# The last 768 inner columns of each expert: weights stationary in column tiles, their eight steps placed singly

## The chip, the cores and the metric

The kernel runs on one NeuronCore of a Trainium2 chip. The metric is device microseconds of one execution, median of several. TensorE multiplies, VectorE (DVE), ScalarE (ACT) and GpSimd (POOL) do the rest, SyncE (SP) issues most DMAs; SBUF is the working memory, PSUM the eight banks into which TensorE writes.

## The reference

One layer of a trunk: a token mixer (attention and Fourier mixing) and then an expert-choice feed-forward, in float32. The change touches only the second. For 512 latent tokens and 128 context tokens (routed apart) each of 16 experts takes its top tokens, 64 latent and 16 context rows, 80 in all:

```python
aff = softmax(einsum('td,de->te', xt, w_router)); cap = 2 * T // 16
g, idx = top_k(aff.T, cap)
xe = xt[idx]                                            # D = 1024
hid = silu(einsum('ecd,edf->ecf', xe, w_gate)) * einsum('ecd,edf->ecf', xe, w_up)   # F = 2816
ye = einsum('ecf,efd->ecd', hid, w_down) * g[..., None]
out = zeros.at[idx].add(ye)
```

Per expert this reads 3 x 1024 x 2816 floats of weights, 34.6 MB, and uses each once for 80 rows.

## The kernel before, in words

The experts are one long stretch after the token mixer. Each expert is a list of steps, `parts(e)`: F is cut in three groups of 1024, 1024 and 768 inner columns (`GW` = 256, 256, 192 for each of four column tiles). A gate/up step, ("gu", G, k), multiplies one block of 128 rows of D with all gate and up columns of group G; there are 8 for each group. A down step, ("d", G, c), multiplies two blocks of 128 inner columns with w_down; groups have 4, 4 and 3 of them. `ORDER` sets the sequence on TensorE: gu0, gu1, d0, gu2, d1, d2; 35 steps. All matmuls here go through one helper, line 997, and use TensorE as four column tiles of 32 columns: in each gate/up step the 96 padded token columns are the stationary operand (three groups of 32) and the weights move past, 512 columns at a time (384 in group 2). One float32 matmul is recorded as two weight loads and two matmuls.

After gu of a group ACT takes SiLU of the gate half (L1833), DVE multiplies by the up half (L2429, `gated`) and transposes the product in 32 x 32 blocks (L2436, `turned`), since the result has tokens on partitions; the down steps use that as stationary operand with w_down moving.

The weights come by SP in pairs of steps (`PAIR_W`, 17 pairs for each expert), 2 MB each (1.5 MB in gu2), into a ring of `RS` = 8 slots; the last down step has a 1 MB block of its own (`last_block`, two buffers). Before pair n is issued SP waits on the semaphore `w_used` for the second step of pair n - 8. `used_up` and `FREE` are counts of the same semaphore, by the place of a step in the order. POOL gathers the rows of expert e + 2 and scatters the results.

The last expert has a tail of its own. ACT, after its SiLU of group 1, issues loads of the summed result into `fin` tiles (L1875): four of them where the ring's slots have a free end, and the fifth, together with `gg_c` (L1879), after `FREE[0]`, the last step of d0. Then it squares the tiles (`tokens_square`, L1866), two before the last SiLU and three after; POOL makes the rstd, DVE finishes each tile (L2473, L2475; `finish`), copies halves of the gains (L2486) and then takes the last expert's context rows (L2517). There the down steps of group 2 do all context matmuls first and the latents after.

Of the kernel before, what the change touches and what calls it, by code (L numbers as in the profile page):

```python
# [136 lines left out]
def gate_up_blocks(w_gate, w_up):  # L137

    both = np.stack([np.asarray(w_gate)[0], np.asarray(w_up)[0]]).reshape(2, E_, KD, P, FF)
    wide = both[..., 0:2048].reshape(2, E_, KD, P, 2, 4, 256).transpose(1, 4, 2, 3, 5, 0, 6)  # L140
    rest = both[..., 2048:].reshape(2, E_, KD, P, 4, 192).transpose(1, 2, 3, 4, 0, 5)
    return side_by_side(wide.reshape(E_, 2 * KD, P, 2048)), side_by_side(rest.reshape(E_, KD, P, 1536))


def down_blocks(w_down):


    w, blocks, r = np.asarray(w_down)[0], [], 0
    for n in GW:
        blocks.append(w[:, r:r + 4 * n].reshape(E_, 4, n // 32, 32, D).transpose(0, 2, 1, 3, 4).reshape(E_, n // 32, P, D))  # L150
        r += 4 * n
    blocks = side_by_side(np.concatenate(blocks, 1))
    return side_by_side(blocks[:, 0:NF // 2 - 1]), np.ascontiguousarray(blocks[:, NF // 2 - 1])
# [42 lines left out]
def program(nc, a, o):  # L196
# [5 lines left out]
    with ExitStack() as ctx:  # L202
# [116 lines left out]
        hid = at("hid", E0 + 14336, [P, 3, 256])  # L319
        hidT = [at(f"hidT{i}", E0 + 17408 + i * 3072, [P, 3, GW[i]]) for i in range(NGRP)]  # L320
        yr = at("yr", E0 + 4096, [P, D])
# [281 lines left out]
        def number(e):  # L603
            return e[0] + e[1]
# [9 lines left out]

        ORDER = (("gu", 0), ("gu", 1), ("d", 0), ("gu", 2), ("d", 1), ("d", 2))

        def parts(e):
            return [(kind, e, G, k) for kind, G in ORDER for k in (range(KD) if kind == "gu" else range(0, GD[G], 2))]

# [12 lines left out]
        for e_ in range(E_):  # L632
            for kind_, G_ in ORDER:
                same = [x for x in parts(e_) if (x[0], x[2]) == (kind_, G_) and x != last_of(e_)]
                PAIR_W += [(same[i], same[i + 1]) for i in range(0, len(same), 2)]
        assert len(PAIR_W) == PAIRS * E_
# [358 lines left out]
        def _(pe):  # L995
# [404 lines left out]

            def gate_up(e, G):

                n = 2 * GW[G]
                for k in range(KD):
                    if k == 0 and G == 0:
                        pe.wait_ge(x_add, val(e, 2, 3))
                    if k == 0 and G == 2:
                        pe.wait_ge(hid_ready, val(e, NGRP, 1))
                    elif k == 0 and not is_first(e):
                        pe.wait_ge(hid_ready, val(e, NGRP, 0 if G == 0 else -1))  # L1410
                    w = arrived(("gu", number(e), G, k))
                    for g in range(3):
                        for x in range(4):
                            last = mm(ps[32 * x:32 * x + 32, group_bank(G) + g, 0:n], xeT[:, k, 32 * g:32 * g + 32],
                                      w[:, x * n:(x + 1) * n], k == 0, k == KD - 1)
                    last.then_inc(w_used, 1)

            def down(e, G):  # L1420

                pe.wait_ge(hidT_ready, val(e, NGRP, G + 1))
                if G == 0 and not is_first(e):
                    pe.wait_ge(yr_ready, val(e, 2, 0))
                def latents(c, w):
                    first, last_ = G == 0 and c == 0, G == 2 and c == GD[G] - 2
                    for i in range(2):
                        for x in range(4):
                            h0 = i * D + x // 2 * 512
                            last = mm(ps[32 * x:32 * x + 32, 3, :], hidT[G][:, x % 2, 32 * (c + i):32 * (c + i) + 32],  # L1430
                                      w[:, h0:h0 + 512], first and i == 0, last_ and i == 1)
                    return last

                def context(c, w):
                    first, last_ = G == 0 and c == 0, G == 2 and c == GD[G] - 2
                    for x in range(4):
                        last = mm(ps[32 * x:32 * x + 32, 4, :], hidT[G][:, 2, 32 * (c + x // 2):32 * (c + x // 2) + 32],
                                  w[:, x * 512:x * 512 + 512], first, last_)
                    return last

                blocks = range(0, GD[G], 2)

                if is_last(e) and G == 2:
                    for c in blocks:
                        last = context(c, arrived(("d", number(e), G, c)))
                    last.then_inc(ctx_summed, 1)
                    for c in blocks:
                        latents(c, weights(("d", number(e), G, c))).then_inc(w_used, 1)
                else:
                    for c in blocks:  # L1450
                        w = arrived(("d", number(e), G, c))
                        latents(c, w)
                        context(c, w).then_inc(w_used, 1)

# [47 lines left out]
            def multiply_expert(e):  # L1502

                if is_first(e):
                    first_gate_up()
                else:
                    gate_up(e, 0)
                    gate_up(e, 1)
                down(e, 0)
                gate_up(e, 2)  # L1510
                down(e, 1)
                down(e, 2)

# [4 lines left out]
        def _(act):  # L1518
# [308 lines left out]
            def silu(e, G):  # L1827

                act.wait_ge(w_used, used_up("gu", e, G))
                if G > 0 or not is_first(e):  # L1830
                    act.wait_ge(hid_ready, val(e, NGRP, G))
                b = group_bank(G)
                act.activation(sil[:, :, 0:GW[G]], ps[:, b:b + 3, 0:GW[G]], ACT.Silu).then_inc(sil_ready, 1)  # L1833

# [45 lines left out]
            act.wait_ge(xs_ready, E_)  # L1880
            for i in range(2):
                tokens_square(i)
            silu(last, 2)
            for i in range(2, NT):
                tokens_square(i)
# [11 lines left out]
        def _(dve):  # L1897
# [525 lines left out]
            def gated(e, G):  # L2423

                dve.wait_ge(sil_ready, val(e, NGRP, G + 1))
                if G > 0 or not is_first(e):
                    dve.wait_ge(hidT_ready, val(e, NGRP, G))
                n, b = GW[G], group_bank(G)
                dve.tensor_tensor(hid[:, :, 0:n], sil[:, :, 0:n], ps[:, b:b + 3, n:2 * n], ALU.mult).then_inc(hid_ready, 1)  # L2429
# [20 lines left out]
            def expert_vector(e):  # L2450
# [7 lines left out]
                gated(e, 2)  # L2458
                turned(e, 2)
                if not is_last(e):  # L2460
# [27 lines left out]

            for i in range(2):
                finish(i)  # L2490
            gated(last, 2)
            turned(last, 2)
            for i in range(2, NT):
                finish(i)
# [75 lines left out]
```

## Time and profile before

| | |
|---|---|
| median of 3 runs | 1908.02 us (1907.75 to 1909.06) |
| the profiled execution, its span | 1909.65 us, 1907.8 us |
| PE busy in the span | 1877.1 us (98%) |
| weight loads on PE busy | 886.7 us (46%) |
| DVE, ACT, POOL busy | 28%, 16%, 7% |
| HBM read | 625.83 MB |

The span is cut into 40 slices on the page. From the 13th on, which is the experts' stretch, both PE and DMA show 9 in nearly every slice, and PEclk shows 9 throughout. A busy PE is not PE at its peak; what one set of matmuls takes has to be read from their spacing. Weight loads (PEld) run beside matmuls.

### The profile page before, as it was taken

How to read it: one execution, taken by the hardware profiler on the slowest of the kernel's cores; microseconds unless marked ns; L12 is line 12 of the kernel's file. 1: busy time of each engine (PE TensorE's matmuls, PEld its weight loads, DVE VectorE, ACT ScalarE, POOL GpSimd, SP SyncE). 2: the span in 40 equal slices, each digit the busy share in tenths (PEclk: the TensorE clock that was granted, in tenths of full speed). 3: DMA queues.
4: the chain of work that ended last, by engine and by line, in shares of the span. 5: the costliest groups of instructions: out<-in, count | busy, mean ns of one | idle time of the engine just before them, and what ended most of it. 6: DMA issues, size and time to landing. Idle time of an engine off the chain costs nothing.

```text
span 1907.8 us, 36676 instructions
## 1 busy us (share of the span) xinstructions
PE 1877.1 (98%) x16685; PEld 886.7 (46%) x16685; DVE 533.9 (28%) x971; ACT 298.3 (16%) x544; POOL 139.0 (7%) x222
## 2 busy tenths in 40 slices
PE   6999999999999999999999999999999999999998
PEld 3999888889833333333333333333333333333332
DVE  2687466656461110101101110111101010110114
ACT  4322345543310000000000000000000000000001
POOL 2000000000211010101000010101000010100003
PEclk9999999999999999999999999999999999999999
DMA  8744111123489999999999999999999999999996
GB/s 352 306 159 162 60 48 47 64 97 123 174 346 421 421 425 419 418 426 418 426 419 424 421 423 421 417 416 419 416 419 422 409 418 420 418 418 418 418 409 257
DMA packets 63011, 644.66 MB, mean 338 GB/s; under 512 B 7536, under 2 KB 10112, under 8 KB 22416
## 3 DMA queue, kind: packets, MB, share of 16 engines
q1 hardware_dynamic: 55392, 618.38, 78.0%
q0 software_dynamic: 6608, 20.85, 3.4%
q8 instruction: 131, 2.15, 0.4%
q10 hardware_dynamic: 864, 3.15, 0.4%
q14 instruction: 16, 0.13, 0.0%
HBM read 625.83 MB, written 16.52 MB: 337 GB/s over the span
## 4 chain that ended last, share of the span: by engine, by line
PE 93%; DMA 3%; DVE 2%; POOL 1%; issue 0%; ACT 0%; SPq 0%; POOLq 0%; DVEq 0%; ACTq 0%
PE ps L997 91%; DMA ring<-in_w_gu 1%; DMA fin<-ysum_dram 1%; PE ps L1178 1%; DVE m_dump L1992 1%; DMA m_half<-in_w_mod_rows 0%; DMA x<-in_x_sample 0%; PE ps L1005 0%; PE ps L1100 0%; DVE in_lo L1968 0%; DVE Gs L2053 0%; PE ps L1307 0%; PE ps L1201 0%; POOL rsx L844 0%; DMA xe<-xn_dram,idx_g 0%
## 5 line engine op out<-in xcount | busy, mean ns | idle before, releaser
L997 PE MATMUL ps<-ring,xeT 128*32 128x512 f32 (+1 forms) x9216 | 914.2, 557 | 1.7 <-DVE xeT L2332 1.3
L997 PEld LDWEIGHTS ps<-ring,xeT 128*32 128x32 f32 x9216 | 297.3, 110 | 610.9 <-issue 607.0
L997 PE MATMUL ps<-ring,hidT 128*32 128x512 f32 x3840 | 418.0, 592 | 0.0
L2429 DVE TENSOR_TENSOR hid<-sil,ps 128x768 f32<-128x768 f32 (+1 forms) x48 | 42.6, 887 | 896.8 <-ACT sil L1833 896.8
L997 PEld LDWEIGHTS ps<-ring,hidT 128*32 128x32 f32 x3840 | 124.2, 110 | 284.4 <-issue 284.4
L1833 ACT ACTIVATE sil<-ps 128x768 f32<-128x768 f32 (+1 forms) x48 | 36.3, 757 | 954.9 <-PE ps L997 954.3
L997 PE MATMUL ps<-hT_hi,gq_hi 128*128 128x320 f32 x256 | 86.6, 338 | 0.0
L997 PE MATMUL ps<-in_hi,hT_hi 128*128 128x384 f32 x240 | 82.3, 343 | 0.2 <-DVE in_lo L1968 0.2
L997 PE MATMUL ps<-in_lo,hT_hi 128*128 128x384 f32 x240 | 80.5, 336 | 0.0
L997 PE MATMUL ps<-in_hi,hT_lo 128*128 128x384 f32 x240 | 80.4, 335 | 0.0
L997 PE MATMUL ps<-hT_hi,gq_lo 128*128 128x320 f32 x256 | 79.2, 309 | 0.0
L997 PE MATMUL ps<-hT_lo,gq_hi 128*128 128x320 f32 x256 | 79.0, 309 | 0.0
L925 POOL COPY idx_g<-idxT 128x1 int32 x42 | 13.7, 367 | 855.5 <-DVE xs L2411 855.5
L2442 DVE COPY yb<-ps 16x512 f32<-16x512 f32 x15 | 10.4, 696 | 190.8 <-PE ps L997 190.8
L1840 ACT ACTIVATE yr<-ps,gA 64x512 f32<-64x512 f32 x30 | 20.5, 683 | 262.2 <-PE ps L997 262.0
L1992 DVE CUSTOM_DVE_ANT_0 m_dump<-m_half,sil_row 128x1024 f32<-128x1024 f32 x48 | 58.7, 1223 | 3.2 <-DMA m_half<-in_w_mod_rows 1.7
L2075 DVE TENSOR_REDUCE negm<-ps 128x1 f32<-128x640 f32 (+1 forms) x60 | 40.2, 712 | 37.9 <-PE ps L997 37.5
L1678 ACT ACTIVATE pr<-ps,negm 128x640 f32<-128x640 f32 (+1 forms) x60 | 42.0, 705 | 53.2 <-DVE negm L2075 53.2
L997 PEld LDWEIGHTS ps<-hT_hi,gq_hi 128*128 128x128 f32 x256 | 48.2, 188 | 2.8
L876 POOL DMA_INDIRECT xe<-xn_dram,idx_g x48 | 46.6, 971 | 37.9 <-POOL idx_g L925 11.1
L997 PEld LDWEIGHTS ps<-hT_lo,gq_hi 128*128 128x128 f32 x256 | 48.4, 189 | 0.2
L997 PEld LDWEIGHTS ps<-hT_hi,gq_lo 128*128 128x128 f32 x256 | 48.1, 188 | 0.0
(278 smaller groups left out, 1513.4 us busy)
## 6 DMA issues: line engine op xcount, KB each, us to landing
ring<-in_w_gu SPq DMA_DIRECT2D x128, 2048.0 KB, 24.8
ring<-in_w_dn SPq DMA_DIRECT2D x80, 2048.0 KB, 19.1
ring<-in_w_gu_rest SPq DMA_DIRECT2D x64, 1536.0 KB, 20.2
last_block<-in_w_dn_last SPq DMA_DIRECT2D x16, 1024.0 KB, 20.4
m_half<-in_w_mod_rows SPq DMA_DIRECT2D x12, 1024.0 KB, 5.6
in_slab<-in_w_in_blocks SPq DMA_DIRECT2D x6, 1536.0 KB, 6.5
gq<-in_w_gates SPq DMA_DIRECT2D x16, 512.0 KB, 3.4
slab<-in_w_mod_blocks SPq DMA_DIRECT2D x3, 2048.0 KB, 16.4
```

The source lines that it names most:

```text
L876: pool.indirect_dma_start(xe[:, g, :], None, rows, bass.IndirectOffsetOnAxis(ap=idx_g[g][:, :], axis=0)).then_inc(done, 16)
L925: pool.tensor_copy(idx_g[g][:, :], idxT[:, g, bass.ds(e + 2, 1)]).then_inc(idxg_set, 1)
L997: return pe.matmul(out, lhsT, rhs, start=first, stop=last, **kw)
L1178: last = pe.transpose(ps[:, 4, n * P:(n + 1) * P], pr[2 * (i % 2) + 1][:, j * P:(j + 1) * P], ident)
L1678: act.activation(pr[2 * (i % 2) + c][:, 0:w], ps[:, 2 * c:2 * c + 2, :].rearrange("p b n -> p (b n)")[:, 0:w], ACT.Exp, bias=negm[:, n:n + ...
L1833: act.activation(sil[:, :, 0:GW[G]], ps[:, b:b + 3, 0:GW[G]], ACT.Silu).then_inc(sil_ready, 1)
L1840: last = act.activation(yr[0:CL, 512 * n:512 * n + 512], ps[CL * n:CL * n + CL, 3, :], ACT.Copy, scale=gA[CL * n:CL * n + CL, bass.ds(numb ...
L1992: dve.tensor_tensor_reduce(m_dump[:, :], m_half[h % 2][:, b % 2, :], sil_row[:, c, :], 1.0, 0.0, ALU.mult, ALU.add, modT[:, 4 * NMB + b, c ...
L2075: dve.tensor_reduce(negm[:, n:n + 1], ps[:, 2 * c:2 * c + 2, :].rearrange("p b n -> p (b n)")[:, 0:w], AXX, ALU.max, negate=True).then_inc ...
L2429: dve.tensor_tensor(hid[:, :, 0:n], sil[:, :, 0:n], ps[:, b:b + 3, n:2 * n], ALU.mult).then_inc(hid_ready, 1)
L2442: dve.tensor_copy(yb[CL:CT, :], ps[CL + 32:CT + 32, 4, :]).then_inc(yb_high, 1)
```

## The change

For group 2 the operands of gate/up change places. 32 columns of the weights become stationary in each of the four column tiles, and the 80 token columns (no longer 96) move: 2 halves (gate, up) x 6 blocks of 128 inner columns x 4 tiles = 48 matmuls of 80 columns in a step, where there were 12 of 384. The result has inner columns on partitions and tokens on the free axis, in banks 0 (gate) and 1 (up), so it goes to the down steps without a transpose; SiLU and product shrink from 576 to 480 columns, and the context rows of d2 from 32 to 16 columns. The layouts of the weights on the host follow.

The order of the steps is now written by letters: g = gu0, 1 = gu1, u = gu2, 0 = d0, 9 = d1, 8 = d2. Fourteen experts have `WOVEN`, the first and the last `APART`. The pairs are sorted by their first step, except in the last expert, which keeps the order by groups. The last expert squares and finishes three tiles, not two, ahead of its last SiLU and product.

```diff
-    rest = both[..., 2048:].reshape(2, E_, KD, P, 4, 192).transpose(1, 2, 3, 4, 0, 5)
+    rest = both[..., 2048:].transpose(1, 2, 3, 0, 4)
...
-        ORDER = (("gu", 0), ("gu", 1), ("d", 0), ("gu", 2), ("d", 1), ("d", 2))
+        STAGES = (("gu", 0), ("gu", 1), ("d", 0), ("gu", 2), ("d", 1), ("d", 2))
+        WOVEN = "gggggggg111u11u11u10u00u09u9u9u9888"
+        APART = "gggggggg11111111u0u0u0u0u9u9u9u9888"
...
+            turns = APART if e in (0, E_ - 1) else WOVEN
+            return [(LETTERS[c][0], e, LETTERS[c][1], next(steps[LETTERS[c]])) for c in turns]
...
+            PAIR_W += pairs if e_ == E_ - 1 else sorted(pairs, key=lambda pair: place[pair[0]])
...
+            def gate_up_turned(e, k):
+                if k == 0:
+                    pe.wait_ge(hid_ready, val(e, NGRP, 1))
+                w = arrived(("gu", number(e), 2, k))
+                for half in range(2):
+                    for f in range(GD[2]):
+                        for x in range(4):
+                            c0 = half * GD[2] * P + f * P + 32 * x
+                            last = mm(ps[32 * x:32 * x + 32, half, f * CT:(f + 1) * CT], w[:, c0:c0 + 32], xeT[:, k, 0:CT],
+                                      k == 0 and f == 0, k == KD - 1 and f == GD[2] - 1)
+                last.then_inc(w_used, 1)
+            def inner(G, b, g):
+                if G == 2:
+                    return hid2[:, b, 32 * g:min(32 * g + 32, CT)]
+                return hidT[G][:, g, 32 * b:32 * b + 32]
...
+                if c == 0 and G == 2:
+                    pe.wait_ge(hid_ready, val(e, NGRP, 3))
...
+                if G == 2:
+                    up = ps[:, 1, 0:GD[2] * CT].rearrange("p (f t) -> p f t", f=GD[2])
+                    dve.tensor_tensor(hid2[:, :, :], sil2[:, :, :], up, ALU.mult).then_inc(hid_ready, 1)
+                    return
...
                 gated(e, 2)
-                turned(e, 2)
...
-            for i in range(2):
+            for i in range(3):
                 tokens_square(i)
             silu(last, 2)
-            for i in range(2, NT):
+            for i in range(3, NT):
                 tokens_square(i)
```

## Rows read from the trace of the kernel before

**Rows 1.** Windows: busy us (x instructions) of PE, PEld, DVE, ACT, POOL, PEclk, DMA, GB/s.

```profile
1150.00:1200.00 50.00, 50.00 (x516) 16.55 (x512) 3.87 (x4) 1.62 (x2) 0.00 (x0) 1.00 1.01 427
1750.00:1800.00 50.00, 50.00 (x520) 16.66 (x516) 7.29 (x9) 1.73 (x3) 0.00 (x0) 1.00 1.00 419
```

**Rows 2.** Waits of PE: the only one on a transfer (us in total, times, longest).

```profile
PE ps L997 <- DMA ring<-in_w_gu: 0.4, 1, 0.4
```

**Rows 3.** Groups of PE by form, whole span: the experts' matmuls (busy us, mean ns).

```profile
L997 PE MATMUL ps<-ring,xeT 128*32 128x512 f32 x6144 | 663.6, 592 | 1.7 <-DVE xeT L2332 1.3 <-DMA ring<-in_w_gu 0.4
L997 PE MATMUL ps<-ring,hidT 128*32 128x512 f32 x3840 | 418.0, 592 | 0.0
L997 PE MATMUL ps<-ring,xeT 128*32 128x384 f32 x3072 | 250.6, 486 | 0.0
```

**Rows 4.** Timeline of PE, start and length: gu2 and the d1, d2 ring steps behind it.

```profile
1014.97 15.66 PE L997 MATMUL ps<-ring,xeT 128*32 128x384 f32 x192
1030.45 15.63 PE L997 MATMUL ps<-ring,hidT 128*32 128x512 f32 x144
```

**Rows 5.** Timeline of PE at 526.6 us: 32-column weights, 2 moving columns.

```profile
526.60 0.26 PE L997 MATMUL ps<-row_numbers,onehot 128*32 128x2 bf16 x16
526.84 0.20 PE L997 MATMUL ps<-row_numbers 128*32 128x2 bf16 x4
```

**Rows 6.** Timeline of PEld: float32 loads of 128 columns, each before 128 moving columns.

```profile
225.53 0.74 PEld L997 LDWEIGHTS ps<-vr,aT 128*128 128x128 f32 x6
```

**Rows 7.** DMA queues: packets, MB, share; the first of 650 to 1680, second whole span.

```profile
q1 hardware_dynamic: 31808, 422.60, 97.2%
...
q8 instruction: 131, 2.15, 0.4%
```

**Rows 8.** One pair's issue and its landing (last number), twelve experts apart.

```profile
755.05 0.33 SPq L810 DMA_DIRECT2D ring<-in_w_dn  x1
ring<-in_w_dn SPq DMA_DIRECT2D x1, 2048.0 KB, 19.0
...
1775.11 0.33 SPq L810 DMA_DIRECT2D ring<-in_w_dn  x1
ring<-in_w_dn SPq DMA_DIRECT2D x1, 2048.0 KB, 16.1
```

**Rows 9.** The last expert: weight issues and landings, the loads on ACT's queue (q10).

```profile
1854.97 0.33 SPq L810 DMA_DIRECT2D ring<-in_w_dn  x1
ring<-in_w_dn SPq DMA_DIRECT2D x1, 2048.0 KB, 18.0
1860.49 0.43 SPq L781 DMA_DIRECT2D last_block<-in_w_dn_last  x1
last_block<-in_w_dn_last SPq DMA_DIRECT2D x1, 1024.0 KB, 24.2
1855.04 10.56 ACTq L1875 DMA_DIRECT2D fin<-ysum_dram  x5
gg_c<-gg_dram ACTq DMA_DIRECT2D x1, 512.0 KB, 24.4
q10 hardware_dynamic: 269, 1.02, 21.2%
```

**Rows 10.** Timelines of ACT and DVE in the tail: start, length, idle before.

```profile
1880.75 0.65 ACT L1833 ACTIVATE sil<-ps 128x576 f32<-128x576 f32 x1 [6.44 <-PE ps L997]
1887.61 1.06 ACT L1866 ACTIVATE f_dump<-fin 128x1024 f32<-128x1024 f32 x1 [1.50 <-DMA fin<-ysum_dram]
1890.31 1.28 DVE L2473 SCALAR_TENSOR_TENSOR fin<-fin,rsx,gg_c 128x1024 f32<-128x1024 f32 x1 [0.72 <-POOL rsx L845]
1891.63 1.23 DVE L2475 TENSOR_TENSOR fin<-fin,x 128x1024 f32<-128x1024 f32 x1
1892.77 0.85 DVE L2486 COPY zgA<-gg_l 64x512 f32<-64x512 f32 x2
1894.54 0.74 DVE L2517 SCALAR_TENSOR_TENSOR yrB<-ps,gB,zfB 64x512 f32<-64x512 f32 x1
```

More of the change, by code:

```diff
@@ L632, in program @@
         for e_ in range(E_):
-            for kind_, G_ in ORDER:
+            pairs = []
+            for kind_, G_ in STAGES:
                 same = [x for x in parts(e_) if (x[0], x[2]) == (kind_, G_) and x != last_of(e_)]
-                PAIR_W += [(same[i], same[i + 1]) for i in range(0, len(same), 2)]
+                pairs += [(same[i], same[i + 1]) for i in range(0, len(same), 2)]
+            PAIR_W += pairs if e_ == E_ - 1 else sorted(pairs, key=lambda pair: place[pair[0]])
         assert len(PAIR_W) == PAIRS * E_
@@ L1420, in down @@
-            def down(e, G):
-                pe.wait_ge(hidT_ready, val(e, NGRP, G + 1))
-                if G == 0 and not is_first(e):
-                    pe.wait_ge(yr_ready, val(e, 2, 0))
-                def latents(c, w):
-                    first, last_ = G == 0 and c == 0, G == 2 and c == GD[G] - 2
-                    for i in range(2):
[L1428 to L1453, printed above, removed]
@@ new lines, in gate_up @@
+            def gate_up(e, G, k):
+                if k == 0 and G == 0:
+                    pe.wait_ge(x_add, val(e, 2, 3))
+                if k == 0 and not is_first(e):
+                    pe.wait_ge(hid_ready, val(e, NGRP, 0 if G == 0 else -1))
+                n = 2 * GW[G]
+                w = arrived(("gu", number(e), G, k))
+                for g in range(3):
+                    for x in range(4):
+                        last = mm(ps[32 * x:32 * x + 32, group_bank(G) + g, 0:n], xeT[:, k, 32 * g:32 * g + 32],
+                                  w[:, x * n:(x + 1) * n], k == 0, k == KD - 1)
+                last.then_inc(w_used, 1)
@@ new lines, in inner, with down_latents @@
+            def inner(G, b, g):
+                if G == 2:
+                    return hid2[:, b, 32 * g:min(32 * g + 32, CT)]
+                return hidT[G][:, g, 32 * b:32 * b + 32]
+            def down_latents(G, c, w):
+                first, last_ = G == 0 and c == 0, G == 2 and c == GD[G] - 2
+                for i in range(2):
+                    for x in range(4):
+                        h0 = i * D + x // 2 * 512
+                        last = mm(ps[32 * x:32 * x + 32, 3, :], inner(G, c + i, x % 2), w[:, h0:h0 + 512],
+                                  first and i == 0, last_ and i == 1)
+                return last
@@ new lines, in down_context, with down @@
+            def down_context(G, c, w):
+                first, last_ = G == 0 and c == 0, G == 2 and c == GD[G] - 2
+                rows = CC if G == 2 else 32
+                for x in range(4):
+                    last = mm(ps[32 * x:32 * x + rows, 4, :], inner(G, c + x // 2, 2), w[:, x * 512:x * 512 + 512], first, last_)
+                return last
+            def down(e, G, c):
+                if c == 0 and G == 2:
+                    pe.wait_ge(hid_ready, val(e, NGRP, 3))
+                elif c == 0:
+                    pe.wait_ge(hidT_ready, val(e, 2, G + 1))
+                if c == 0 and G == 0 and not is_first(e):
+                    pe.wait_ge(yr_ready, val(e, 2, 0))
+                w = arrived(("d", number(e), G, c))
+                down_latents(G, c, w)
+                down_context(G, c, w).then_inc(w_used, 1)
@@ L1455, in first_part, with down_last @@
+            def down_last(e):
+                pe.wait_ge(hid_ready, val(e, NGRP, 3))
+                for c in range(0, GD[2], 2):
+                    last = down_context(2, c, arrived(("d", number(e), 2, c)))
+                last.then_inc(ctx_summed, 1)
+                for c in range(0, GD[2], 2):
+                    down_latents(2, c, weights(("d", number(e), 2, c))).then_inc(w_used, 1)
             def first_part(G, ks, groups):
@@ L1505, in multiply_expert @@
                     first_gate_up()
[L1506 to L1512, printed above, removed]
+                for kind, n, G, k in parts(number(e)):
+                    if kind == "d" and not (is_last(e) and G == 2):
+                        down(e, G, k)
+                    elif kind == "gu" and G == 2:
+                        gate_up_turned(e, k)
+                    elif kind == "gu" and not is_first(e):
+                        gate_up(e, G, k)
+                if is_last(e):
+                    down_last(e)
             for e in range(E_):
@@ L2487, in half_rows @@
                 link(copied)
-            for i in range(2):
+            for i in range(3):
                 finish(i)
             gated(last, 2)
-            turned(last, 2)
-            for i in range(2, NT):
+            for i in range(3, NT):
                 finish(i)
```

34 lines of the change are left out of this document (14 added, 20 removed).

## The prediction

> **What bounds the kernel now.** I read windows first, then PE's waits, then PE's groups and timeline, then the transfers. The windows show the experts' stretch with PE busy all the time and the DMA engines at a share of 1.00 to 1.01, moving 419 to 427 GB/s [rows 1]. Both look like the bound. PE waits for weights 0.4 us in the whole run [rows 2], so PE sets the pace: one pair's issue recurs 1020.06 us later after twelve experts, 85.0 us each [rows 8]. What must be read is how far behind PE the transfers are. The pair at 755.05 is the last ring pair of an expert. It is issued when the first pair of d0 is used, and before its own use lie one more pair of d0, gu2 and d1: 5.1 + 15.5 + 10.3 = 30.9 us by the spacings below. It lands after 19.0, so 11.9 us ahead of use; twelve experts on, after 16.1, 14.8 ahead [rows 8]. The transfers gain 2.9 us in twelve experts, 0.24 for each. So the loads alone would need 84.8 us for an expert: PE is the bound by 0.3%, with a stock of 12 to 15 us of landed weights, and the DMA engines are the bound right behind it. A gain on PE counts until this stock is used up.
>
> **PE's part.** Spacing of a set of four matmuls: 192 matmuls of 384 columns span 15.66 us, 47 spacings and one length of 0.486, so 0.323 us; 144 of 512 columns give (15.63 - 0.592)/35 = 0.430 [rows 3, 4]. The difference is 0.835 ns per column, with 2 ns beside it. A gu2 step has 6 sets: 1.94 us, eight take 15.5 us. The new step has 48 matmuls, 96 as recorded, 24 sets of 80 columns. By the line above a set takes 67 + 2 = 69 ns, a step 1.66 us, eight 13.2 us. Can weight loads keep up? Six float32 loads of 128 columns, each before 128 moving columns (107 ns by the line), take 0.74 us, at most 123 ns each [rows 6], so loads lie beside matmuls and add at most 16 ns to a set. Bounds of a step: 24 x 67 = 1.60 and 24 x 83 = 2.0 us. I take 1.66: the form nearest in tile shape (four column tiles, 32 columns) is that of rows 4. Gain on PE: 0.28 x 8 = 2.2 us for an expert, 35.6 us for sixteen (bounds 43 and -7).
>
> **Instruction supply.** A new step has 192 instructions in 1.66 us, 8.6 ns for each; gu2 now has 48 in 1.94. The 40 matmuls of 2 columns with their 40 loads start within 0.27 us, four column tiles, 3.4 ns for one instruction [rows 5]. That shows the engine can, for 80 in a row; whether it can for 192 no row shows. The Trainium skill (Runtime: NRT & Kernel Launch, section Instruction fetch mechanics) speaks of an issue floor of about 20 cycles for an instruction. By that a step would take 192 x 16.7 = 3.2 us and the time would be near 2070 us; the trace disagrees with it at 3.4 ns. The single placement of the steps helps here: between two of them stand one to three steps of 48 instructions in 2.57 us, so 240 to 336 instructions come in 4.2 us or more.
>
> **The transfers' part.** Bytes of weights, pairs and slots are as before. Added are instructions: PE's 33370 (loads and matmuls) come in 131 packets of 16 KB, 255 in each [rows 7]. The change adds 128 steps x 144 = 18432, 72 packets. One took 0.4% x 16 x 1908/131 = 0.93 us of one engine, so 72 take 4.2 us of all sixteen; at the pace of the rest (16 KB at 427 GB/s over 16 engines, 0.61 us) 2.7 us. I take 2.7, bounds 0 and 4.2. This delays every landing behind it. The stock of 12 us is gone after 12/(2.2 - 0.2) = 6 experts; from there PE waits for pairs, and of 35.6 us on PE only what the last landings allow is left. The woven order holds a slot one to three steps longer before it is free again. With 8 slots and PE standing at the pair that lands, at least five pairs, some 25 us, are still queued, so the engines don't run dry; cost zero. The gated product comes after the last u step, with one d1 step (2.57 us) ahead of d2; SiLU and product took 0.65 + 0.76 for 576 columns and the transpose is gone, so it is hidden, and so is the scaling of the next rows behind it.
>
> **The end**, step by step in the last expert, since all hangs there. Before: the second pair of d1 lands at 1854.97 + 18.0 = 1873.0, the last block at 1860.49 + 24.2 = 1884.7 [rows 9]. The first pair of d1 stood 2 MB ahead; at 418 GB/s less the 21.2% of ACT's queue that is 6.2 us, so 1866.8. PE used it at 1880.4, when gu2 ended (the SiLU starts at 1880.75 [rows 10]). After: the order is u0u0u0u0u9u9u9u9888. The first 9 waits for that pair, T. From T come 9u9u9u, then the last 9: the last u ends at T + 3 x 2.57 + 3 x 1.66 = T + 12.7.
>
> T moves by two terms. Instructions: +2.7. The fin loads: ACT issues them when gu1 ends, 1855.04 now. The stock is gone by then, so gu1 ends about 12 us earlier, at 1843. At 21% of the engines, four of them (2.1 MB, 4.9 us of all engines) are then through before T, where before only 2.0 us' worth was (1857.5 to 1866.8 at 21%); with 0.4 for the fifth, +3.3. So T = 1872.8 and the last u ends at 1885.5. PE is there in time: the pair of gu2 ahead puts its u0u0 at 1870.3 and the fifth u at 1872.
>
> Behind the last u stand: semaphore and SiLU 0.9, two squares of 1.06 + 0.19 each with rstd of 1.5 behind them (1887.61 to 1890.31 is 2.7 for one), two finishes of 1.28 + 1.23 with 0.04 between, and the half rows 1.7. That is 0.9 + 1.25 + 1.5 + 2 x 2.55 + 1.75 = 10.5, and the context rows are taken at 1896.0, where L2517 now starts at 1894.54 [rows 10]. The context sums are ready earlier (last block 1888.5, sums 1889.4) and the latents too (1894.5). From L2517 on nothing changes: +1.5 us. PE ends 4 us earlier and gains nothing, because the last SiLU now stands late in DVE's chain.
>
> **Sum.** The profiled execution took 1909.65, 1.63 more than the median. 1909.65 + 1.5 = 1911.15, less 1.63: **1909.5 us** as a median, no change that can be told; this kernel's measurement tells 0.2%, 3.8 us.
>
> **Rivals.**
> - *The two delays of T don't come* (instructions ride free, the earlier fin loads take only idle time). T stays 1866.8, the end comes 6 us earlier than above: 1903.5. For it: single packets have some slack, 1.01 is no exact share. Against: all sixteen engines are full until 1880. Chance 0.20.
> - *The DMA engines are not the bound I read*, and most of PE's gain comes through: 1908.0 - 35.6 = 1872.4 at best, 1885 in part. For it: PE never waited. Against: the constant share of 1.00 and landings 16 to 25 us after issue. Chance 0.05.
> - *The other side: the fifth fin tile and gg_c come late.* They wait for the last d0 step, now behind four u steps, 1870.3 and not 1865.4. gg_c landed 24.4 us after its issue [rows 9]; with the same delay it lands at 1895.1, the last finish starts there and not at 1891.8, and the end is 3.4 us later still: 1913. It decides when gg_c takes over 21 us. For it: the measured delay. Against: four tiles ahead of it are through by then. Chance 0.15.
> - *Instructions don't come at 8.6 ns.* From a step of 1.94 us on PE has lost; a stall of 0.5 us in each step, half a packet, makes 128 x (0.5 - 0.28) = +28 us: 1936. For it: 192 is beyond what rows 5 show, and the fetch shares full engines. Against: 3.4 ns in rows 5, single placement. The far end, a step of 3.2 us, would give 128 x 1.26 = +161 us, 2069. Chance 0.12 in all, 0.02 of it for the far end.
>
> The forecast has 0.48. **Chances:** faster by over 0.2% takes the first two rivals less the part of the first within the bound, 0.22; slower takes the last two less a part of the third, plus the forecast's own edge, 0.28; same 0.50. The forecast's own range is 1905 to 1912 (instruction term 0 to 4.2, fin term 1 to 4). The range of 8 in 10 reaches to the first and third rival, 1902 to 1917, and leaves the second and the fourth out.
>
> **What would show it.** Right: a spacing of 69 ns in the new sets and 1.66 us for a step; PE's waits on ring transfers zero in the first five experts, then some 2 us for each; an expert at 82.8 us at first and at 84.8 to 85.0 later; 200 or more instruction packets; fin loads issued at about 1843. Wrong: a step of 2 us or more, a later expert under 84.3 us, gg_c landing behind the finish of the fourth tile.

## The result, and the profile after

| | before | after |
|---|---|---|
| median | 1907.88 us (4 runs, 1906.99 to 1909.06) | 1945.65 us (4 runs, 1943.19 to 1946.44) |
| ratio | | 1.0193, 95% interval 1.018 to 1.0206 |
| span of the profiled execution | 1907.8 us | 1941.4 us |
| TensorE busy, weight loads | 98%, 46% | 96%, 61% |
| packets of TensorE instructions | 131 | 203 |

The change costs 37.8 us, where 1909.5 was forecast with 1917 as the upper end. The first views are those that the prediction began with. Windows, same columns as [rows 1]: TensorE still shows busy all the time, and the transfers have become slower, 394 and 404 GB/s against 427 and 419. The granted clock is 1.00 in both stretches.

```profile
1150.00:1200.00 50.00, 50.00 (x793) 25.60 (x789) 5.76 (x7) 4.30 (x6) 1.48 (x1) 1.00 0.99 394
1750.00:1800.00 50.00, 50.00 (x712) 27.41 (x708) 4.03 (x5) 3.53 (x5) 3.31 (x5) 1.00 1.00 404
```

TensorE's waits in the experts' stretch (us in total, times, longest), for [rows 2]. Not one is for a transfer. 38 waits are ended by "issue", that is by nothing that the profile knows; such a wait is called a stall below.

```profile
PE ps L1006 <- issue: 47.0, 38, 2.1
PE ps L1006 <- DVE hid L2458: 0.9, 1, 0.9
```

Groups by form, for [rows 3]: the turned matmuls are the second line, and the idle time stands mostly ahead of them.

```profile
L1006 PE MATMUL ps<-ring,hidT 128*32 128x512 f32 x3072 | 367.8, 592 | 7.4 <-issue 7.3
L1006 PE MATMUL ps<-xeT,ring 128*32 128x80 f32 x12288 | 262.4, 233 | 38.5 <-issue 38.3
```

The timeline of TensorE in the stretch `9u9u9u9` of one expert (start, length, last the idle time before) shows where. Add up the records between two idle times: 20+1+3+86+1+9+8 = 128, then 12+1+3+86+1+9+16 = 128. A matmul record has one load record beside it, so here each stall comes 256 instructions after the last, wherever in a step that falls, and the matmuls behind the stalls start 6.2 and 6.5 us apart. Over the whole stretch the number of the matmul behind a stall keeps its remainder by 128, but for a drift of about three for each expert.

```profile
946.92 2.35 PE L1006 MATMUL ps<-ring,hidT 128*32 128x512 f32 x20 [0.92 <-issue]
949.07 0.23 PE L1006 MATMUL ps<-xeT,ring 128*32 128x80 f32 x1
949.10 0.60 PE L1006 MATMUL ps<-ring,hidT 128*32 128x512 f32 x3
949.14 2.02 PE L1006 MATMUL ps<-xeT,ring 128*32 128x80 f32 x86
950.95 0.59 PE L1006 MATMUL ps<-ring,hidT 128*32 128x512 f32 x1
950.98 0.39 PE L1006 MATMUL ps<-xeT,ring 128*32 128x80 f32 x9
951.19 1.22 PE L1006 MATMUL ps<-ring,hidT 128*32 128x512 f32 x8
953.14 1.49 PE L1006 MATMUL ps<-ring,hidT 128*32 128x512 f32 x12 [0.73 <-issue]
954.42 0.23 PE L1006 MATMUL ps<-xeT,ring 128*32 128x80 f32 x1
954.45 0.60 PE L1006 MATMUL ps<-ring,hidT 128*32 128x512 f32 x3
954.49 2.02 PE L1006 MATMUL ps<-xeT,ring 128*32 128x80 f32 x86
956.31 0.59 PE L1006 MATMUL ps<-ring,hidT 128*32 128x512 f32 x1
956.33 0.38 PE L1006 MATMUL ps<-xeT,ring 128*32 128x80 f32 x9
956.54 2.08 PE L1006 MATMUL ps<-ring,hidT 128*32 128x512 f32 x16
959.62 0.63 PE L1006 MATMUL ps<-ring,hidT 128*32 128x512 f32 x4 [1.01 <-issue]
```

A packet of the instruction queue, q8, carries 16 KB, 255 or 256 instructions by [rows 7]. Each holds one DMA engine for about 1.0 us. Such packets start at 950.7, 957.2, 963.3 and 969.5. The stalls that end at 953.14, at 959.62 and, behind the lines shown, at 965.75 end 2.4 to 2.5 us after the start of the first three. From 925 to 975 the queue's row has 7 packets (first line below); in the same 50 us of the kernel before it has 4. The second line is the whole span.

```profile
q8 instruction: 7, 0.11, 0.9%
...
q8 instruction: 203, 3.33, 0.7%
```

The weights are far from late. The pair of [rows 8], the last ring pair of an expert, landed 19.0 and 16.1 us after its issue in the kernel before. Here it takes 14.2 us in expert 3 (expert 2's landing is not recorded) and 9.2 in expert 14, and by the semaphore counts it is there 16.5 and 22.1 us ahead of its use, where 11.9 and 14.8 stood: TensorE has fallen behind the transfers.

```profile
846.81 0.33 SPq L819 DMA_DIRECT2D ring<-in_w_dn  x1
ring<-in_w_dn SPq DMA_DIRECT2D x1, 2048.0 KB, 14.2
...
1800.48 0.33 SPq L819 DMA_DIRECT2D ring<-in_w_dn  x1
ring<-in_w_dn SPq DMA_DIRECT2D x1, 2048.0 KB, 9.2
```

The 33.6 us of span by place, from the semaphore counts at the ends of steps: the first expert ends 6.5 us later (630.2, was 623.7), experts 1 to 14 take 85.2 to 88.1 us instead of 85.0 (+19.9 in sum), the last 88.7 (+3.7), and from the last step to the end of the span it is 12.7 us, was 9.1 (+3.6). The starts of matmuls in the experts' stretch have 42 gaps of over 0.6 us, 62.7 us together (from start to start; the 47.0 above count only from the modelled end of the matmul before).

### The profile page after: what moved, and what is told of

It reads as the page before. It is cut to its first block, busy times and chain, and to the rows that moved or that the text cites. A ratio compares the mean times of both kernels' runs of the same rounds, so it can differ in the third digit from the quotient of the medians.

```text
span 1941.4 us, 55076 instructions
## 1 busy us (share of the span) xinstructions
PE 1859.6 (96%) x25901; PEld 1181.9 (61%) x25901; DVE 520.2 (27%) x955; ACT 297.0 (15%) x544; POOL 141.4 (7%) x222
## 4 chain that ended last, share of the span: by engine, by line
PE 92%; issue 3%; DVE 2%; DMA 2%; POOL 1%; ACT 0%; POOLq 0%; SPq 0%; DVEq 0%; ACTq 0%
PE ps L1006 90%; PE ps L1187 1%; DVE m_dump L2022 1%; DMA xn_dram<-xq 1%; DMA xe<-xn_dram,idx_g 1%; DMA m_half<-in_w_mod_rows 0%; PE ps L1014 0%; PE ps L1109 0%; DMA x<-in_x_sample 0%; POOL rsx L853 0%; DVE in_lo L1998 0%; DVE Gs L2083 0%; POOL rsx L854 0%; PE ps L1316 0%; PE ps L1210 0%
## 5 line engine op out<-in xcount | busy, mean ns | idle before, releaser
L1006 PE MATMUL ps<-ring,xeT 128*32 128x512 f32 x6144 | 681.9, 592 | 2.6 <-DVE xeT L2362 1.3
L1006 PE MATMUL ps<-ring,hidT 128*32 128x512 f32 x3072 | 367.8, 592 | 7.4 <-issue 7.3
L1006 PEld LDWEIGHTS ps<-xeT,ring 128*32 128x32 f32 x12288 | 255.7, 110 | 98.6 <-issue 92.2
L1006 PE MATMUL ps<-xeT,ring 128*32 128x80 f32 x12288 | 262.4, 233 | 38.5 <-issue 38.3
L1006 PEld LDWEIGHTS ps<-ring,hidT 128*32 128x32 f32 x3072 | 148.4, 110 | 146.4 <-issue 127.0
L2463 DVE TENSOR_TENSOR hid<-sil,ps 128x768 f32<-128x768 f32 x32 | 30.5, 954 | 612.6 <-ACT sil L1863 612.6
L2458 DVE TENSOR_TENSOR hid<-sil,ps 128x480 f32<-128x480 f32 x16 | 10.5, 653 | 418.2 <-ACT sil L1863 418.2
L1006 PE MATMUL ps<-ring,hid 128*32 128x512 f32 (+1 forms) x768 | 90.1, 592 | 1.5 <-DVE hid L2458 0.9
L1006 PEld LDWEIGHTS ps<-ring,hid 128*32 128x32 f32 (+1 forms) x768 | 35.7, 106 | 49.6 <-issue 47.5
```

The source lines that it names most:

```text
L1006: return pe.matmul(out, lhsT, rhs, start=first, stop=last, **kw)
L2458: dve.tensor_tensor(hid2[:, :, :], sil2[:, :, :], up, ALU.mult).then_inc(hid_ready, 1)
```

## The experiments

Theory: TensorE's instructions arrive in blocks of 256, one block at a time, about 6.2 us each while the DMA engines are full, and roughly one block ahead of use; where a stretch asks for more, TensorE stands. A block is what one packet of q8 carries. Rivals: the turned matmul itself, an engine that can't issue an instruction each 8.6 ns, the alternation of steps, late weights.

### The old orientation with more instructions (split4, split2)

The kernel before, its gu2 matmuls cut into four, with the operands where they were; split2 has `n // (2 if G == 2 else 1)` and cuts them into two.

```diff
-                        for x in range(4):
-                            last = mm(ps[32 * x:32 * x + 32, group_bank(G) + g, 0:n], xeT[:, k, 32 * g:32 * g + 32],
-                                      w[:, x * n:(x + 1) * n], k == 0, k == KD - 1)
+                        m = n // (4 if G == 2 else 1)
+                        for c0 in range(0, n, m):
+                            for x in range(4):
+                                last = mm(ps[32 * x:32 * x + 32, group_bank(G) + g, c0:c0 + m],
+                                          xeT[:, k, 32 * g:32 * g + 32], w[:, x * n + c0:x * n + c0 + m],
+                                          k == 0 and c0 == 0, k == KD - 1 and c0 + m == n)
```

> The kernel before, with each gate/up matmul of group 2 (384 columns) cut into four of 96: the same products and order of steps, but 192 instructions in each of the eight steps where there were 48. Theory (instruction blocks): TensorE's instructions arrive in blocks of 256, one at a time, some 6.2 us from one to the next in the experts' stretch. The eight steps stand in a row and need 6 blocks in 15.8 us; less the lead of one or two blocks TensorE falls 9 to 21 us behind in each expert: 2050 to 2250 us. Rival (the turned operands themselves cost): they are not turned here, so only 2 ns for each added set, about 1912 us. Rival (the engine cannot issue at 8 ns an instruction): 9.9 ns is asked here, a step would be evenly longer and there would be no gaps at block ends.

> As the kernel before, but each gate/up matmul of group 2 cut into two of 192 columns: 96 instructions in a step, 3 blocks in 15.6 us. Theory (instruction blocks at 6.2 us each): 18.6 us are needed, less the lead of a block or two, so 0 to 3 us lost in an expert: 1908 to 1950 us, far nearer to the kernel before than the cut in four. Rival (turned operands): 1910 us.

split4 took 2166.64 us, ratio 1.1347 (1.1328 to 1.1366), split2 1920.28, 1.0061 (1.0044 to 1.0078). The timeline of split4 inside its eight cut steps shows exactly 128 matmuls between two stalls, and starts 6.22, 4.02 and 6.21 us apart:

```profile
1004.00 2.85 PE L997 MATMUL ps<-ring,xeT 128*32 128x96 f32 x128 [2.69 <-issue]
1010.22 2.85 PE L997 MATMUL ps<-ring,xeT 128*32 128x96 f32 x128 [3.36 <-issue]
1014.24 2.85 PE L997 MATMUL ps<-ring,xeT 128*32 128x96 f32 x128 [1.17 <-issue]
1020.45 2.85 PE L997 MATMUL ps<-ring,xeT 128*32 128x96 f32 x128 [3.37 <-issue]
```

So neither the turned form nor the alternation is needed for the loss; more instructions for the same products make it. split2 has 155 packets and stalls of 5.6 us in sum.

split4 also shows what the 6 us hang on. While TensorE stands, the ring fills up and the weights' transfers run out. Windows from packet to packet, same columns as [rows 1]:

```profile
1018.08:1023.85 5.77, 2.85 (x128) 2.63 (x128) 0.00 (x0) 0.00 (x0) 0.00 (x0) 1.00 0.87 344
1023.85:1027.36 3.51, 1.25 (x31) 1.25 (x35) 0.00 (x0) 0.00 (x0) 0.00 (x0) 0.78 0.03 9
```

Of the intervals between packets under 7 us, the 15 with a DMA share under 0.25 are 3.4 to 4.0 us long, and the 38 with a share over 0.97 have a median of 6.0. The start 4.02 us after the last, above, belongs to a packet that came 3.65 us after the one before it; the share fell to 0.77 and 0.61 in the two microseconds from 1010 to 1012.

### Half the change each: the order alone, the orientation alone (order_alone, row_order)

In words:

```text
 order_alone: WOVEN, APART, sorted pairs, three tiles ahead of the last SiLU; gate_up(e, 2, k) as before
 row_order:   turned steps; turns = "gggggggg111111110000uuuuuuuu9999888"
```

> Half of the change alone: the order of the steps by letters (WOVEN, APART), the sorted pairs and the three tiles ahead of the last SiLU, but gate/up of group 2 as before, 12 matmuls of 384 columns in a step. Theory (the loss is the delivery of instructions, in blocks of 256, one at a time): steps of 48 instructions in 1.94 us and 2.57 us ask for a block every 12 us or more, so no stall nobody releases, 85.0 us for every expert from the second on, about 131 instruction packets. What is left is the tail: with 64-column tiles the last SiLU came late in VectorE's chain and cost 5.1 us of span (1912.9 against 1907.8) at an end of the last u step of 1889.3. Here it ends no later, so 1910 to 1914 us. Rival (changing between steps and pairs of different groups costs by itself, through slots held longer or banks changed): 86 us or more for an expert, 1925 us and above.

> The other half alone: the changed kernel's 32-column turned steps, but all eight in a row behind d0, in all sixteen experts. Theory: 1536 instructions in a row are six blocks of 256; at 5 to 6.2 us for each that cannot be read ahead, the stretch takes 28 to 34 us in place of 13.2, as the eight cut steps did in the kernel with 384-column matmuls cut into four (100 to 103.6 us for an expert). So 97 to 103 us for an expert and 2100 to 2170 us in all, with stalls at matmul numbers that keep their remainder by 256. Rival (the stalls come from alternating between the two kinds of step, or from the waits between them): eight in a row would run at 1.66 us each with at most one stall, 82.8 to 86 us for an expert, 1880 to 1925 us.

order_alone: 1913.85 us, 1.0032 (1.002 to 1.0043), 131 packets, 85.09 us for each of the experts 1 to 14, waits of 0.9 us in all. row_order: 2165.40 us, 1.1351 (1.1332 to 1.137), 99.3 to 102.8 us for each of the experts 1 to 14; the eight turned steps took 30.3 us of it in the mean. Its timeline: the first 226 matmuls run without a wait, then the block rhythm sets in.

```profile
996.98 4.17 PE L1006 MATMUL ps<-xeT,ring 128*32 128x80 f32 x226
1004.98 4.49 PE L1006 MATMUL ps<-xeT,ring 128*32 128x80 f32 x128 [3.82 <-issue]
1011.19 5.89 PE L1006 MATMUL ps<-xeT,ring 128*32 128x80 f32 x256 [1.72 <-issue]
1021.15 3.79 PE L1006 MATMUL ps<-xeT,ring 128*32 128x80 f32 x128 [4.07 <-issue]
```

The two halves don't add: the order costs 5.7 us, the orientation in a row 257. The single placement, which the change combines with it, saves 220 of these.

One rival for a part of the 257 is the clock. The mean granted clock was 0.953 in row_order and 0.970 in split4, and 0.78 from 1010 to 1028 us in row_order, where TensorE stood for much of the time. The 27 other steps of an expert took 70.7 us together in both, 69.5 in the kernel before, so outside the eight steps the clock cost at most 1.2 of the 16 us by which an expert is longer; inside them its part was not separated. In the changed kernel the mean is 0.998.

### Lighter transfers (light_loads)

The changed kernel; for experts 2 to 14 only the first quarter of each pair is loaded (the sums use stale weights there).

```diff
+                cut = 1 if n < 2 * PAIRS or e == E_ - 1 else 4
                 if kind == "d":
-                    sp.dma_start(dst[:, :], w_dn[e, (sum(GD[:G]) + k) // 4]).then_inc(w_ld[n % RS], 16)
+                    sp.dma_start(dst[:, 0:4096 // cut], w_dn[e, (sum(GD[:G]) + k) // 4][:, 0:4096 // cut]).then_inc(w_ld[n % RS], 16)
... (the gate/up pairs likewise)
```

> The changed kernel, but in experts 2 to 14 only the first quarter of each ring pair's bytes is loaded (the rest of the slot keeps old weights; this leaves out three quarters of these weights). The instructions are the same. Theory, first form (instruction blocks are slow because the DMA engines are full): the gaps go, an expert takes 82.8 us and not 86.6, about 1896 us. Second form (a block takes 6.2 us whatever the engines do): the gaps stay, 1943 us. Rival (weights land late): the gaps go too, but then the gaps would not have stood at multiples of 256 instructions.

1899.76 us, 0.996 (0.9946 to 0.9974). With the DMA engines at 0.41 the same 203 packets come nearly always in time; one block followed another after 4.6 us (1084.7, 1089.3), and the 18 packet intervals with a DMA share under 0.25 have a median of 3.8 us. Most experts with light loads take 82.80 to 83.2 us (one 83.8), the 82.8 of the prediction; in the last two, where full loads run again, 88. 12 stalls of 15.2 us in sum are left, mostly where the loads are full. The window:

```profile
1150.00:1200.00 50.00, 50.00 (x1104) 36.99 (x1097) 3.22 (x4) 0.81 (x1) 0.00 (x0) 1.00 0.41 131
```

So the 6 us of a block come of the full DMA engines, and TensorE by itself could have had all 2.2 us of an expert: it issues 192 instructions in 1.66 us, 8.6 ns for each, when they are there.

### The same work in another order (even)

```diff
-        WOVEN = "gggggggg111u11u11u10u00u09u9u9u9888"
+        WOVEN = "gggggggg1u11u11u11u10u00u09u99u9888"
```

> The changed kernel with another order in the fourteen inner experts: gggggggg1u11u11u11u10u00u09u99u9888. Each u step then has two others on its far side: 288 instructions in 6.8 us, one block per 6.05 us, where the order of the change has stretches of 240 in 4.23 us (9u9u9u9). First and last expert unchanged. Theory (one block at a time, 6.2 us each on full DMA engines, about one block of lead): the stalls in the inner experts shrink from 2 to 4 us each to under 0.7, so the pace is 82.8 us until the landed stock is gone and then that of the transfers, 84.8 by my reading of the kernel before. The first expert keeps its +6.5 us, the last its +3.7, the tail +5: 1912 to 1924 us. Rival (each fetched block costs its own stall, wherever it falls): 203 packets, the same 2 to 4 us for each expert, 1938 to 1948 us.

1926.63 us, 1.0099 (1.0082 to 1.0115): the stalls are halved but not gone, the time is 2.6 us above the theory's range, and there is something new at the last expert, a wait for weights:

```profile
PE ps L1006 <- issue: 22.0, 28, 1.9
PE ps L1006 <- DMA ring<-in_w_gu_rest: 4.7, 1, 4.7
```

The cause is in the landings. The same pair, 13 experts apart, lands at 625.42 + 21.5 = 646.9 and at 1725.17 + 35.2 = 1760.4. The pace is (1760.4 - 646.9)/13 = 85.65 us for an expert, slower than TensorE, which took 84.7 over these experts.

```profile
625.42 0.33 SPq L821 DMA_DIRECT2D ring<-in_w_gu  x1
ring<-in_w_gu SPq DMA_DIRECT2D x1, 2048.0 KB, 21.5
...
1725.17 0.33 SPq L821 DMA_DIRECT2D ring<-in_w_gu  x1
ring<-in_w_gu SPq DMA_DIRECT2D x1, 2048.0 KB, 35.2
```

### Half the instructions: column tiles of 64 (wide64, wide64_row)

```diff
-                        for x in range(4):
-                            c0 = half * GD[2] * P + f * P + 32 * x
-                            last = mm(ps[32 * x:32 * x + 32, half, f * CT:(f + 1) * CT], w[:, c0:c0 + 32], xeT[:, k, 0:CT],
+                        for x in range(2):
+                            c0 = half * GD[2] * P + f * P + 64 * x
+                            last = mm(ps[64 * x:64 * x + 64, half, f * CT:(f + 1) * CT], w[:, c0:c0 + 64], xeT[:, k, 0:CT],
```

wide64_row has the eight turned steps in a row as well.

> The changed kernel with two column tiles of 64 columns in the turned steps and not four of 32: 24 matmuls of 80 columns, 96 instructions, the same streaming time of 1.66 us as long as a load of 64 columns (some 55 ns) stays under 69 ns. Theory (instruction blocks): two ordinary steps and one of these are 192 instructions in 6.8 us, the gaps go and an expert takes 82.8 us on TensorE; by the landings the loads need 84.8, so 1872 to 1908 us. If a change of tile shape costs some 0.1 us at each of 16 changes, 1.6 us more for an expert. Rival (turned operands are slow in themselves): gaps stay, above 1930 us.

> The turned steps with two column tiles of 64 columns, 24 matmuls and 96 instructions in a step, and all eight in a row behind d0 in all sixteen experts. Two things are tested. First, the price of a change between four tiles of 32 and two of 64: with the order of the change the u step took 1.79 us and the step behind it 2.73. If the change itself is what costs, steps inside the row take 1.66 us, and an expert 27 x 2.575 + 8 x 1.66 + 0.3 = 83.1 us on TensorE; if the wide tile costs, they stay at 1.79. Second, what bounds an expert when TensorE asks for less: 768 instructions in 13.3 us are three blocks, which one block of lead at 6.2 us each serves with 0 to 4 us of stall; and the transfers, 84.8 us by my reading. So 84.8 to 86.5 us for an expert, later experts at least 84.5, and 1903 to 1925 us. Rival (the DMA engines are no bound there and blocks come in time): 83.1 us for every expert, 1877 to 1885 us.

wide64: 1914.32 us, 1.0034 (1.0021 to 1.0046); the stalls are gone, but each expert takes 85.11 us. wide64_row: 1918.22, 1.0053 (1.0036 to 1.007), experts 84.4 to 86.2. Timeline of wide64, a turned step between two others: 1006.49 to 1008.30 is 1.81 us, where 1.66 was due, and the semaphore counts give 1.79 for it and 2.73 (was 2.58) for the step behind.

```profile
1001.20 5.36 PE L1006 MATMUL ps<-ring,xeT 128*32 128x512 f32 x48
1006.49 1.88 PE L1006 MATMUL ps<-xeT,ring 128*64 128x80 f32 x48
1008.30 1.92 PE L1006 MATMUL ps<-ring,xeT 128*32 128x512 f32 x16
```

In wide64_row the first turned step takes 1.79 and the undisturbed ones behind it 1.66. In the changed kernel, whose turned steps keep the four tiles of 32, a turned step between two others takes 1.66 where no stall falls in it. So it is the change between tile shapes that costs, 0.13 us in and 0.15 us out, eight times 0.28 in an expert of wide64, all of the gain. Its row of 768 instructions stalls again, 128 matmuls apart:

```profile
1016.42 7.68 PE L1006 MATMUL ps<-xeT,ring 128*64 128x80 f32 x215
1024.79 4.64 PE L1006 MATMUL ps<-xeT,ring 128*64 128x80 f32 x128 [0.68 <-issue]
1030.73 1.67 PE L1006 MATMUL ps<-xeT,ring 128*64 128x80 f32 x41 [1.29 <-issue]
```

### The tail, and a version built from this (wide64_tail, wide64_fours)

```diff
 wide64_tail:  turns of the last expert = "gggggggg111111110000uuuuuuuu9999888"
 wide64_fours: turns = "gggggggg111111110000uuuu99uuuu99888" if e in (0, E_ - 1) else "gggggggg1111uuuu11110000uuuu9999888"
 both:
-            for i in range(3):
+            for i in range(2):
                 tokens_square(i)
...
-            for i in range(3):
+            for i in range(2):
                 finish(i)
```

> The kernel with two column tiles of 64 (1914.3 us) with only its last expert changed: steps in the order of before (all eight turned steps in a row behind d0) and two, not three, result tiles squared and finished ahead of the last SiLU. It prices the tail term. Theory: in the 64-column kernel the last u step ended at 1889.3 and not 1880.4, and what stands behind it on ACT and VectorE (10.5 us by the sum of the prediction, 10.3 measured) set the end, 5.1 us late, though TensorE was only 1.5 us late. With the eight steps in a row they end at about 1882 to 1883 even with one stall of 1 to 3 us, the fifth result tile becomes the last link again, and 3 to 5 us come back: 1909 to 1911.5 us. Rival (the delay comes from the transfers, later by the added instruction packets): the end stays at 1913 to 1915.

> A version built from what the runs showed. 64-column turned steps, 96 instructions each, in two groups of four: gggggggg1111uuuu11110000uuuu9999888 in the inner experts, gggggggg111111110000uuuu99uuuu99888 in the first and last, two result tiles ahead of the last SiLU. Four steps are 384 instructions, one and a half blocks of 256, so one block of lead serves them without a stall, and the change of tile shape is paid twice, 0.56 us, not eight times. TensorE's own need of an expert is 27 x 2.575 + 8 x 1.66 + 0.56 = 83.4 us against 85.0. Theory: no stalls; the pace is 83.4 at first and 84.7 to 84.9 once the landed stock is gone, since the transfers need that much; TensorE then waits for ring transfers. The end hangs on the last landings and on the result tiles' loads behind them, which come no earlier than in the kernel before by more than some 4 us: 1902 to 1908 us. Rival (the transfers are no bound and the end follows TensorE): 83.4 us for all, 1883 to 1890 us. Rival (the tail is set by the last SiLU even so, or stalls stay): 1909 to 1915.

wide64_tail: 1912.83 us, 1.0023 (1.0014 to 1.0032), a gain of 2.1 us on wide64 by the ratios and not the 3 to 5 expected; the two intervals overlap. The spans are 1910.2 and 1912.9. The last SiLU did move, to 1882.60, and from TensorE's last step to the end it is 7.9 us and no longer 12.6. But now the context gain (gg_c) is late, and two stalls make TensorE's last step 2 us later than in wide64:

```profile
1882.60 0.57 ACT L1863 ACTIVATE sil<-ps 128x480 f32<-128x480 f32 x1 [9.63 <-PE ps L1006]
1892.76 1.28 DVE L2506 SCALAR_TENSOR_TENSOR fin<-fin,rsx,gg_c 128x1024 f32<-128x1024 f32 x1 [1.80 <-DMA gg_c<-gg_dram]
```

wide64_fours: 1917.94 us, 1.0045 (1.0031 to 1.0058). Six experts in its middle take the 83.38 us that were reckoned (83.4), others 84.7 to 86.2 with stalls, 13 in all. And at the end TensorE stands for weights:

```profile
1859.81 4.46 PE L1006 MATMUL ps<-xeT,ring 128*64 128x80 f32 x124
1877.42 6.67 PE L1006 MATMUL ps<-ring,hidT 128*32 128x512 f32 x48 [13.15 <-DMA ring<-in_w_dn]
```

Its landings, one pair 13 experts apart, are at 647.4 and at 1753.35: 85.07 us for an expert, as slow as the kernel before on TensorE.

```profile
621.10 0.33 SPq L823 DMA_DIRECT2D ring<-in_w_gu_rest  x1
ring<-in_w_gu_rest SPq DMA_DIRECT2D x1, 1536.0 KB, 26.3
...
1718.15 0.33 SPq L823 DMA_DIRECT2D ring<-in_w_gu_rest  x1
ring<-in_w_gu_rest SPq DMA_DIRECT2D x1, 1536.0 KB, 35.2
```

The same reckoning (median over the pairs of an expert, 13 experts apart) for the kernels in which the DMA engines' share stayed at 1.01. TensorE's own pace over the same experts stands beside it; where the two differ, the landings did not follow TensorE. The waits are those from 560 us on.

| kernel | packets | landings, us for an expert | TensorE, us for an expert | waits on TensorE |
|---|---|---|---|---|
| before | 131 | 84.78 | 85.0 | 0 |
| order_alone | 131 | 84.78 | 85.1 | 0.9 |
| split2 (four pairs recorded) | 155 | 85.05 | 85.8 | 5.6 |
| wide64_row | 155 | 85.06 | 85.5 | 28.3 |
| wide64_fours | 155 | 85.05 | 84.4 | 23.5 |
| wide64 | 155 | 85.16 | 85.1 | 0 |
| wide64_tail | 155 | 85.15 | 85.1 | 3.0 |
| even | 203 | 85.67 | 84.7 | 27.1 |

24 more packets are 1.5 for an expert and go with 0.28 us more, 72 more are 4.5 and go with 0.89: 0.19 and 0.20 us of all sixteen engines for one packet. split2 has neither turned matmuls nor another order, so the packets are what it shares with the others. The two wide64 kernels, at 85.16 and 85.15, would give 0.25, but there the landings and TensorE can't be told apart. That the packets are the cause is the reading that fits all rows; split2 comes nearest to a run that changes their number alone, and how a packet would do it is open.

## Why the prediction was wrong

**Right: TensorE's part.** The turned step takes 1.66 us wherever neither a stall nor a change of tile shape falls in it, and an expert with light loads 82.8. The bound of the transfers for the kernel before, 84.8, was right too: 84.78. SiLU and product were hidden but for one wait of 0.9 us. What the forecast built on these did not come about: TensorE never used up the stock of landed weights and waited for no pair from 560 us on, and the loads of the result tiles were issued at 1881.4 and not at 1843.

**Wrong, and decisive: "Instruction supply".** This step put the delivery of instructions at nothing in the sum: it took 3.4 ns for one instruction [rows 5] as evidence that 8.6 ns is met. But those 80 instructions, of which [rows 5] print 40, lie inside blocks that had come before: the last packet ahead of 526.6 us starts at 518.0. They show how fast TensorE takes instructions, not how fast they arrive. The supply is 256 in about 6.2 us, 24 ns each, against 8.6 in a turned step. "240 to 336 instructions in 4.2 us or more" was the right density to look at; it had to be put beside that interval, not beside 3.4 ns. The stretch `9u9u9u9` asks for a block each 4.5 us (240 in 4.24) and stalls; `u11u11` (288 in 6.8) asks for one each 6.05 and lies at the edge, and `even`, built of such stretches, still stalled for 22.0 us. The trace of before had the warning: no two of its 131 packets start less than 9.4 us apart, so nothing in it showed that a block could come in 4.5 us, and the upper bound should have been open.

The Trainium skill (Runtime: NRT & Kernel Launch, section Instruction fetch mechanics), which the prediction cited for an issue floor, says in the same place that instructions are refilled in blocks of 256, that the sequencer fetches the next while it executes the present one, and that this is mostly hidden. The 256 agree with the stalls shown here; "mostly hidden" does for the kernel before, with 13 us for a block and no stall, and fails for this one: 62.7 us.

**Wrong, and masked: the price of a packet.** The prediction took 72 packets at the pace of their bytes, 2.7 us, at most 4.2. By the table above they went with 0.2 us each, 14 us. That alone moves the bound of the transfers from 84.78 to 85.67 for an expert (`even`), above TensorE's old 85.0. Put into the prediction's own sum, T becomes 1866.8 + 14 = 1881 even without the term for the result tiles, where TensorE used that pair at 1880.4 before. So by this estimate the change could not have gained without a stall either; no run had 203 packets, full loads and no stalls. (The 6.2 us from which the 1866.8 comes is 6.4 by its own figures; it changes nothing.)

**The rival that came true** is the fourth, given 0.12: a stall of 0.5 us per step, 1936. Measured, 62.7/128 = 0.49 us per turned step. Against the gain of 35.6 that is +27.1; with 3.6 for the tail, 30.7 of the 33.6. The rest, 2.9 us, is spread over gaps too short for that count, and wasn't traced further. That the stalls would come at 0.5 was a guess of half a packet, and that it fits is luck; what was right in it is that the fetch shares the full engines.

**The end.** 10.5 us from the last turned step to the context rows were summed. Counted from 0.3 us before the SiLU's start: in wide64 1899.64 - 1889.6 = 10.0, in the changed kernel 1928.08 - 1917.1 = 11.0. The sum held within 0.5 us. What the late SiLU costs shows from TensorE's last step to the end of the span: 12.5 to 12.8 us in after, order_alone, wide64 and even, where the last expert's turned steps stand singly; 7.9 in row_order, wide64_row and wide64_tail, where they stand in a row; 9.1 in before. row_order and wide64_row also have three tiles ahead of the SiLU, so it is the place of the last turned step that costs, and not the third tile. Of the span of order_alone, 7.1 us over before, this is 3.4; 1.6 lie in the experts' steps and 2.2 ahead of them. The +1.5 forecast rested on a last turned step at 1885.5, reached by no kernel here with full loads and that order of the last expert (1889.6 in wide64). The third rival (late gg_c) did not occur in the changed kernel, where gg_c landed 5.4 us after its issue; it did in wide64_tail.

```profile
1917.38 0.57 ACT L1863 ACTIVATE sil<-ps 128x480 f32<-128x480 f32 x1 [9.30 <-PE ps L1006]
1928.08 0.74 DVE L2549 SCALAR_TENSOR_TENSOR yrB<-ps,gB,zfB 64x512 f32<-64x512 f32 x1
```

**Is there a better version?** Not among these. TensorE needs 85.0 and the transfers 84.78; between them lie 0.2 us for an expert, 3.5 in all, under the 3.8 that this measurement tells. Every turned step pays for its gain on TensorE with packets on the other side. What is left to try, and was not run, is fewer bytes or fewer instructions.

**Open:** how far ahead a block is asked for (the stalls fit one block, and row_order ran 226 matmuls before its first), why a packet of 1 us on one engine costs 0.2 us of all sixteen (its own time would be 0.06), and why a block takes 3.4 us with the DMA engines all but idle, of which its packet is 1.0.

## What to carry to other kernels

Count the instructions of each stretch, not only their time. In this kernel, with its DMA engines full, about 41 in a microsecond arrived (256 in 6.2 us); a stretch of a few hundred above that rate stalled, and the profile put it down to "issue", at multiples of 128 matmul records. Look in the trace of before for the shortest interval between two instruction packets: a change that needs a shorter one has no evidence for it, however fast single instructions follow each other. And where two bounds lie 0.3% apart, price what the change adds to the second before counting its gain on the first.

## What was not expected of the hardware

- Instruction blocks, asked for as fast as they come: 6.0 to 6.2 us each at a DMA share over 0.97, 3.4 to 4.0 at one under 0.25 (split4, row_order); the stalls lie at multiples of 256 instructions.
- 16 KB instruction packets went with 0.19 to 0.20 us each taken from the weights' transfers, five times their share by bytes (0.0375).
- Going from four column tiles of 32 to two of 64 took 0.13 us, going back 0.15 us.
- A step of 48 matmuls of 80 columns takes 1.66 us in four tiles of 32; 24 such matmuls in two tiles of 64 take the same 1.66 us.
